# Splitting the next group's weights inside a group's last tile, in the dilated stage of a hybrid decoder step

**Trace summary.** How to read it: one execution, slowest core, us unless ns; L and a number is a source line. 1 busy time by engine, 2 the same in 40 slices (tenths; PEclk the granted TensorE clock), 3 DMA queues, 4 the chain that set the end, 5 groups by cost and what they waited for, 6 DMA issues and landing times. The chain is left out here.

```text
span 1726.5 us, 26349 instructions
## 1 busy us (share of the span) xinstructions
PE 1445.1 (84%) x9116; PEld 1138.1 (66%) x9132; DVE 1083.5 (63%) x2202; ACT 691.2 (40%) x1313; POOL 234.3 (14%) x229
## 2 busy tenths in 40 slices
PE   5999659999899688887669999989955999999910
PEld 2887228878788534555559999978844767767700
DVE  2543778897887656775563223258755777777648
ACT  2211465465654233444180100032213666666534
POOL 0452612212222100000200000000001100100031
PEclk8998779999999779898679999999965999999965
DMA  9230356575654374421530101142116689852254
GB/s 365 78 104 24 89 203 232 183 262 199 236 196 174 122 283 165 109 62 21 231 147 34 67 33 65 50 141 101 57 66 233 232 300 357 345 222 97 85 193 162
DMA packets 79793, 273.00 MB, mean 158 GB/s; under 512 B 12923, under 2 KB 46620, under 8 KB 69324
## 3 DMA queue, kind: packets, MB, share of 16 engines
q1 hardware_dynamic: 63108, 173.07, 28.3%
q0 software_dynamic: 11840, 81.82, 13.6%
q10 hardware_dynamic: 4752, 16.91, 2.4%
HBM read 235.41 MB, written 80.34 MB: 183 GB/s over the span
## 5 line engine op out<-in xcount | busy, mean ns | idle before, releaser
L1242 DVE TENSOR_SCALAR_CACHE_REDUCE hits<-scores,search_ints 128x384 bf16<-128x384 f32 (+2 forms) x192 | 171.0, 940 | 0.9 <-DVE pb L110 0.3
L2806 DVE TENSOR_TENSOR w_moe_rest<-w_moe,w_moe_high 128x1024 fp32r<-128x1024 f32 x128 | 151.6, 1220 | 22.8 <-ACT w_moe_high L2734 18.3
L123 PE MATMUL ps<-h_high,w_mix_high 128*128 128x344 f32 x384 | 127.0, 331 | 19.4 <-DVE h_t_rest L2104 12.7
L2734 ACT CAST w_moe_high<-w_moe 128x1024 fp32r x128 | 131.4, 1046 | 15.4 <-PE ps L125 10.3
L2651 POOL DMA_INDIRECT moe_rows<-h_rows,moe_tokens x32 | 30.8, 963 | 745.3 <-DVE moe_tokens L2798 734.8
L124 PE MATMUL ps<-w_b_rest,hb_high 128*128 128x512 f32 (+1 forms) x384 | 131.2, 342 | 0.0
L124 PE MATMUL ps<-h_t_rest,w_mix_high 128*128 128x344 f32 x384 | 125.5, 327 | 0.0
L125 PE MATMUL ps<-h_high,w_mix_rest 128*128 128x344 f32 x384 | 125.1, 326 | 0.0
L2118 DVE TENSOR_TENSOR prod<-sig,ps 128x688 f32<-128x688 f32 x24 | 20.9, 871 | 164.5 <-ACT sig L2078 164.2
L2699 PE MATMUL ps<-w_moe,moe_hid_t 128*128 x256 | 115.1, 592 | 1.3 <-ACT moe_y L2753 1.3
L123 PE MATMUL ps<-w_moe_high,moe_rows_high 128*128 128x512 f32 x256 | 103.4, 404 | 0.0
(11 more groups left out here) (456 smaller groups left out, 3683.6 us busy)
## 6 DMA issues: line engine op xcount, KB each, us to landing
w_moe<-w_moe SPq DMA_DIRECT2D x16, 2048.0 KB, 9.3
win_s<-win POOLq DMA_DIRECT2D x16, 1279.4 KB, 6.8
w_ada_late<-w_ada_late SPq DMA_DIRECT2D x16, 1024.0 KB, 5.2
w_moe<-w_moe SPq DMA_DIRECT2D x16, 1024.0 KB, 9.0
slot_rows<-moe_y ACTq DMA_DIRECT2D x32, 512.0 KB, 7.2
xb<-x_tiles SPq DMA_DIRECT2D x24, 512.0 KB, 6.6
win_s<-win POOLq DMA_DIRECT2D x8, 1535.2 KB, 7.1
w_mix<-w_mix SPq DMA_DIRECT2D x8, 1408.0 KB, 6.2
```

Of the source, the lines that this page charges most:

```text
L123: nc.tensor.matmul(out, w_high, x_high, start=start, stop=False)
L1242: ch.do(dve.tensor_scalar(hits[j % 2][:, 0:w], k.scores[:, k.score_off[j]:k.score_off[j] + w], level[:, j:j + 1].bitcast(F32), 0.0, ALU.is ...
L2734: nc.scalar.copy(w_hi[:, c, :], w[:, bass.ds(at + c * UW, UW)]).then_inc(hi_ready, 1)
L2806: dve.tensor_tensor(w_lo[:, c, :], w[:, bass.ds(at + c * UW, UW)], w_hi[:, c, :].bitcast(F32), ALU.subtract)\
```

**Starting point.**

| | us |
|---|---|
| time, median of three runs | 1727.68 |
| time of the profiled execution | 1728.35 |
| span of the profiled execution | 1726.5 |
| TensorE matmuls busy (PE) | 1445.1 |
| VectorE busy (DVE) | 1083.5 |
| ScalarE busy (ACT) | 691.2 |
| PE busy, first group, 254 to 363 us | 107.60 of 109 |
| PE busy, second group, 368 to 477 us | 100.56 of 109 |
| PE busy, third group, 482 to 595 us | 103.35 of 113 |

**Task.**

```python
aq, ak, av, iq, ik, iw, bq, bk, bv, ga, gb = split_columns(h @ w_in)
bq = rope_partial(bq.reshape(bsz, seqlen, B_HEADS, HEAD_DIM), pos, ROT_DIM)
bk = rope_partial(bk.reshape(bsz, seqlen, B_HEADS, HEAD_DIM), pos, ROT_DIM)
...
def dilated_group_attend(q, k_rows, v_rows, q_rows, dilation, n_steps):
    key_rows = q_rows[:, None] - dilation * jnp.arange(n_steps + 1)[None, :]
    valid = key_rows >= 0
    ...
    s = jnp.einsum('bqhd,bqjhd->bqhj', q, k, preferred_element_type=jnp.float32) * HEAD_DIM ** -0.5
    s = jnp.where(valid[None, :, None, :], s, -jnp.inf)
    lse = jax.nn.logsumexp(s, axis=-1)
    p = jnp.exp(s - lse[..., None]).astype(v.dtype)
    return jnp.einsum('bqhj,bqjhd->bqhd', p, v), lse
```

**Patch.** In a group's last tile ("closing", not in the very last) each k tile's Q and K products are followed by the V products of the same k tile, and a semaphore tells when the piece of the old weights is no longer read. ScalarE casts the next group's pieces one by one behind that, three before the exponentials of the tile before and five after; VectorE subtracts two pieces before that tile's maxima and six after. Scores and values come after the second k tile; the closing tile's transposes and its own scores move into the next group's first tile. GpSimd makes the activations' rest for that first tile one turn earlier. The splits, products and transposes are the same ones as before.

```diff
@@ -964,7 +964,7 @@
     s_done, max_done, exp_done, pt_done = S("sb_done"), S("maxb_done"), S("expb_done"), S("ptb_done")
     pt_taken_a, pt_taken_v, pv_done, part_ready = S("ptb_taken_act"), S("ptb_taken_dve"), S("pvb_done"), S("part_ready")
     samples_done, samples_taken = S("samples_b_product"), S("samples_b_taken")
-    w2_loaded = S("w_b2_loaded")
+    w2_loaded, piece_used = S("w_b2_loaded"), S("w_b_piece_used")
     first_raw, second_raw = S("hb_first_raw"), S("hb_first_raw_dve")
     first_high, first_rest = S("hb_first_high"), S("hb_first_rest")
     HALF = KD // 2
@@ -1092,24 +1092,41 @@
                                                     tile_position=(0, 32 * q), skip_group_check=True)
                 last.then_inc(samples_done, 1)
 
+            def transposes(n):
+                pe.wait_ge(rotated, n + 1)
+                for j in range(4):
+                    last = nc.tensor.transpose(TR[:, j * P:(j + 1) * P], pb[n % 2][:, j * P:(j + 1) * P], k.identf[:])
+                last.then_inc(trans_done, 1)
+
             for n in range(N):
-                change = n and n % NT == 0
-                if change:
-                    scores(n - 1)
-                    values(n - 2)
+                change, closing = n and n % NT == 0, n % NT == NT - 1 and n < N - 1
                 if n:
                     pe.wait_ge(h_ready, n)
                     pe.wait_ge(qk_taken, n)
+                    if closing:
+                        pe.wait_ge(v_taken, n)
                 for kk in range(KD):
                     if n == 0 and kk % HALF == 0:
                         pe.wait_ge(first_rest, kk // HALF + 1)
                     if change:
                         pe.wait_ge(w_rest, (n // NT - 1) * KD + kk + 1)
                     last = products(n, QK, 0, 512, kk)
+                    if closing:
+                        if kk == KD - 1:
+                            last.then_inc(qk_done, 1)
+                        products(n, V[:, 0:256], 512, 768, kk).then_inc(piece_used if kk < KD - 1 else v_done, 1)
+                        if kk == 1:
+                            scores(n - 1)
+                            values(n - 2)
+                    if change and kk == 1:
+                        transposes(n - 1)
+                if closing:
+                    transposes_of_probs(n - 1)
+                    continue
                 last.then_inc(qk_done, 1)
-                if n >= 1 and not change:
+                if n >= 1:
                     scores(n - 1)
-                if n >= 2 and not change:
+                if n >= 2:
                     values(n - 2)
                 if n:
                     pe.wait_ge(v_taken, n)
@@ -1120,10 +1137,7 @@
                     transposes_of_probs(n - 1)
                 if n % NT == 3:
                     samples(n)
-                pe.wait_ge(rotated, n + 1)
-                for j in range(4):
-                    last = nc.tensor.transpose(TR[:, j * P:(j + 1) * P], pb[n % 2][:, j * P:(j + 1) * P], k.identf[:])
-                last.then_inc(trans_done, 1)
+                transposes(n)
             scores(N - 1)
             values(N - 2)
             transposes_of_probs(N - 1)
@@ -1169,19 +1183,29 @@
             nc.scalar.copy(ht_hi[0][:, HALF:KD], ht[0][:, HALF:KD]).then_inc(h_high, 1)
             modulate(1)
             high_part(1)
+
+            def next_high(n, first, last):
+                g = tiles[n + 1][0]
+                for kk in range(first, last):
+                    if kk < KD - 1:
+                        act.wait_ge(piece_used, (n // NT) * (KD - 1) + kk + 1)
+                    else:
+                        act.wait_ge(v_done, n + 1)
+                    nc.scalar.copy(w_hi[g][:, kk, :], k.w_b[g][:, kk, :]).then_inc(w_high, 1)
+
             for n in range(N):
-                if n and n % NT == 0:
-                    g = tiles[n][0]
-                    act.wait_ge(v_done, n)
-                    act.wait_ge(w2_loaded if g == 2 else w_reloaded, 16)
-                    for kk in range(KD):
-                        nc.scalar.copy(w_hi[g][:, kk, :], k.w_b[g][:, kk, :]).then_inc(w_high, 1)
+                closing = n % NT == NT - 1 and n < N - 1
+                if closing:
+                    act.wait_ge(w2_loaded if tiles[n + 1][0] == 2 else w_reloaded, 16)
+                    next_high(n, 0, 3)
+                    exps(n - 1)
+                    next_high(n, 3, KD)
                 act.wait_ge(qk_done, n + 1)
                 if n >= 2:
                     act.wait_ge(k_stored[n % 2], 16 * (n // 2))
                 nc.scalar.mul(pb[n % 2][:, 0:256], QK[:, 0:256], 0.125)
                 nc.scalar.copy(pb[n % 2][:, 256:512], QK[:, 256:512]).then_inc(qk_taken, 1)
-                if n >= 1:
+                if n >= 1 and not closing:
                     exps(n - 1)
                 act.wait_ge(v_done, n + 1)
                 if n >= 3:
@@ -1210,8 +1234,10 @@
             rest_part(1)
             for n in range(N):
                 pool.wait_ge(rotated, n + 1)
-                if n and n + 1 < N:
+                if n and n + 1 < N and n % NT < NT - 1:
                     rest_part(n + 1)
+                if n % NT == NT - 2 and n + 2 < N:
+                    rest_part(n + 2)
                 b, c = n // 3, n % 3
                 copy_window(2, b, *((0, 6), (6, 11), (11, 16))[c])
                 if c:
@@ -1286,16 +1312,22 @@
                         last = dve.tensor_copy(k.proj_s[:, base + low:base + b], mine[:, low - a:LANE])
                 last.then_inc(samples_taken, 1)
 
+            def next_rest(n, first, last):
+                g = tiles[n + 1][0]
+                for kk in range(first, last):
+                    dve.wait_ge(w_high, (n // NT) * KD + kk + 1)
+                    dve.tensor_tensor(w_lo[g][:, kk, :], k.w_b[g][:, kk, :], w_hi[g][:, kk, :].bitcast(F32), ALU.subtract)\
+                        .then_inc(w_rest, 1)
+
             order = iter([(step, part_no) for step in range(32) for part_no in range(3)])
             for n in range(N):
-                if n and n % NT == 0:
-                    g = tiles[n][0]
-                    for kk in range(KD):
-                        dve.wait_ge(w_high, (n // NT - 1) * KD + kk + 1)
-                        dve.tensor_tensor(w_lo[g][:, kk, :], k.w_b[g][:, kk, :], w_hi[g][:, kk, :].bitcast(F32), ALU.subtract)\
-                            .then_inc(w_rest, 1)
+                closing = n % NT == NT - 1 and n < N - 1
+                if closing:
+                    next_rest(n, 0, 2)
                 if n >= 1:
                     maxima(n - 1)
+                if closing:
+                    next_rest(n, 2, KD)
                 dve.wait_ge(qk_taken, n + 1)
                 rope(ch, dve, pb[n % 2][:, 0:512].rearrange("p (h c) -> p h c", c=HD), tmp1, tmp2, k.rope64[:, row_of(n)], ROT)
                 dve.sem_inc(rotated, 1)
```

**Estimate beforehand.** TensorE was taken to pace the dilated stage, with VectorE's work as cap. Gains of 0.6 and about 2 us at the two changes gave 2.6 us, about 6 with the clock; forecast 1724.0 us, range 1718.0 to 1729.0.

**Effect.** Change in run time: +0.32%.

The change makes the kernel slower by 0.3%: 1727.61 us (median of 20 runs, 1723.41 to 1737.17) against 1722.69 us for the kernel before in 20 runs beside it (1718.28 to 1729.17), ratio 1.0032 with an interval of 1.002 to 1.0044. The profiled execution took 1737.17 us with a span of 1735.4.

The account below looks back on a forecast made before the run.

Parts of the forecast that it names:

- the clock: At each change of group, shorter TensorE waits might keep the granted clock up, bringing some 1.8 us more.
- all of it passing to the stage's end: Dilated stage: the whole gain, 2.6 us without the clock and about 6 us with it, shortens the stage.
- TensorE sets the pace of the stage: Dilated stage: TensorE hardly idles inside a group, but idles 3.19 and 3.49 us at the two changes.
- The sum: Both changes of group together: 2.6 us gained without the clock, about 6 us with it.
- a cap: Around the changes VectorE's unchanged work fills 13.46 of 15 and 13.79 of 16 us, limiting what TensorE can win.
- The way to slower that was named: VectorE waits some 2 us per change for ScalarE's late casts and falls behind: about 1732 us; slower had chance 0.06.
- The local forecast at the change: First change: next group starts at 362.9 instead of 367.5 us, TensorE still idles 3 to 4 us, 0.6 us gained.
- The net of the split: Earlier start less the scores, values and transposes then owed: 0.6 us gained at the first change, about 2 at the second.
- GpSimd's earlier subtraction: GpSimd's activation rest for the next group's first tile, made earlier, only keeps a new wait from arising.

**Why the prediction was wrong.**

- **The sign.** Forecast was a gain of 3.7 us (from 1727.68 to 1724.0), 2.6 us of it without any help from the clock, all of it reaching the stage's end; measured is a loss of 4.9 us (1727.61 against 1722.69 us, ratio 1.0032, interval 1.002 to 1.0044). That the absolute time fell inside the forecast range of 1718 to 1729 us is luck: the kernel before ran at 1722.69 us in the runs beside it and not at the 1727.68 us of its first three. The loss stays within the 0.5% either way that was given a chance of 0.80.
- **The main cause** is that VectorE waits for stores of partial results. A tile's maxima reuse one of two buffers, and the store of that buffer's last contents has to have landed; these waits grew from 6.2 us to 16.0 us in all, and the stage from its first rotation to its last from 314.5 to 324.1 us. With a third buffer, and the change otherwise whole, they vanish and the kernel takes 1715.40 us; the kernel before with the same third buffer takes 1716.82 us. So the loss is gone when this one wait is taken away, and the split as such was never the loss; whether it is a gain in time the runs can't tell (1.4 us between the medians, within the spread).
- **What makes the stores late.** GpSimd copies 44 MB of other outputs, the sample windows, in pieces behind each tile's rotation. With these copies left out, the changed kernel's stores land after a median of 1.8 us (at most 3.5) instead of 6.9 (at most 10.8), the waits are gone and the kernel takes 1716.58 us. The stores were as slow before the change, with a median of 6.9 us too, but all but three of the 24 landed before their buffer was wanted. The change pushes the rotation of the first group's last tile from 354.62 to 362.25 us, and with it the copies, a weight reload and the stores, and they meet in another order: a store issued at 378.3 us, beside the reload, took 10.7 us where one issued at 378.5 us had taken 1.8, and a store that had been issued 0.38 us ahead of the copies came 0.17 us behind them and took 10.8 us instead of 1.8. With the copies and the reload issued earlier again, the waits for these two stores were gone, 11.8 us of waits were left, and the time (1727.77 us, ratio 1.0017, 1.0 to 1.0033) settled nothing; so how the change makes each store late is read from the traces and not shown by the times. That transfers of different issuers share the machinery is what the Trainium skill says in "DMA: Bandwidth & Descriptors", section "Issuing engines are not separate DMA queues": they run on the same DMA engines and interleave, whichever engine started them. The run without copies agrees, 1.8 against 6.9 us for stores that SyncE issues and copies that GpSimd issues.
- **The step that failed** is "all of it passing to the stage's end", and with it the premise that TensorE sets the pace of the stage. The sum followed TensorE through the change of group and took the rest of the tile loop as unmoved. It named VectorE's share of the stretch (13.46 of 15 us) as a cap, but put at nothing what VectorE itself waits for from outside the compute engines, though the kernel before already had 6.2 us of waits of maxima for stores. In its place the runs showed these waits growing by 9.8 us and the stage by 9.5: the stage grew by nearly as much as VectorE waited.
- **The way to slower that was named** had the right engine and the wrong wait. It said VectorE would wait some 2 us at each change inside the split, for ScalarE's late casts, and carry this on, to about 1732 us. Those waits came as forecast, 1.86 and 1.43 us, but they stayed in the run with three buffers, which had the lowest median of all; they are paid for by waits that fell away (2.8 us for the evacuated QK before the rotation among them).
- **The local forecast at the change was right in its timing and too high in its gain.** The first product of the next group was put 16.7 us after the last tile's first one and came after 17.3, and TensorE was to idle 3 to 4 us again and idled 3.15 and 3.58. The net of the split, put at 0.6 us at the first change and 2 us at the second, came to 0.2 us lost and 0.8 us gained, three buffers in both kernels; without the copies it was 0.4 us lost and 1.0 us gained. The sum counted TensorE's gain, but at both changes VectorE comes to the maxima in the next group's first tile straight from its searches, without a wait, with the split and without it; so VectorE, and not an earlier product, says when they start.
- **The clock** gave nothing back: after idle times of 3 us TensorE still ran for a while at 0.63 us a matmul, where it runs at 0.39 inside a group, with granted clocks of 0.89 and 0.79 in the same stretches as before. The point forecast lay nearer to the sum without the clock (2.6 us) than to the one with it (about 6).
- **GpSimd's earlier subtraction**, which the forecast took as a mere guard against a new wait, was not tried alone. Read from the trace: at its old place it would have started behind the last tile's rotation, near 363.5 us, and ended 2.4 us later, past the 361.44 us at which the next group's first product started.

**What to carry to other kernels.**

When a change moves work between engines, list for the engine that paces the loop every wait it has, transfers among them, and ask which of their issue times the change shifts: a pair of buffers in turn whose store lands after 2 us in a quiet moment and after 10 us in a busy one is a wait in hiding, and a shift of half a microsecond against another engine's copies can bring it out. If such a wait is in the profile already, even as 6 us of 1727, add one more buffer first and judge the change after; here that alone was worth 0.5%, while the split of the weights brought 0.6 us of the stage. Compare the pacing engine's waits line by line, before and after, with the length of the stage: 6.2 and 16.0 us in one line told why the stage took 314.5 and 324.1 us, where busy times and the clock told nothing.

**What the runs showed of the hardware.**

- A 132 KB store from SBUF to HBM, issued by SyncE, lands a median of 1.8 us after its issue (1.7 to 3.5) in the changed kernel without the window copies, and a median of 6.9 us (up to 10.8) with them. The Trainium skill, "DMA: Bandwidth & Descriptors", section "Anatomy of one DMA — SWDGE (gpsimd) path", puts the fixed part of a transfer that GpSimd issues at about 2 us; no small store of GpSimd's was measured here, and those of SyncE come in below that, at 1.8 us with the data.
- Which was issued first decides much of it: in the traces of the two kernels 28 stores issued 0.07 to 1.3 us behind a turn's first window copy took 4.2 to 10.8 us, and stores issued 0.15 to 1.1 us ahead of it 1.8 to 4.1 us, but for one beside a weight reload (10.7 us).
- 44 MB of copies cost the stage nothing that can be seen beyond the stores they delay: without them it takes 307.5 us, with them and three buffers 307.6 us.
- The scatter of the times shrinks with the store waits: 20 runs of the changed kernel spread over 14 us, 6 runs of it with three buffers over 6 us. That is few runs, and whether the waits make the scatter was not settled.
